# First head routed in the mixing stage, two heads' queries ahead of the expert sums

## The chip, the cores and the metric

The kernel runs on one core of one Trainium2 chip. The metric is the device time of one execution in microseconds; the median of several runs is compared.

## What is computed

One layer of a hybrid backbone over 512 latent tokens of width 1024, with 256 context tokens. After modulation and a projection come two token mixers (a bidirectional RWKV-7 scan and box pooling), merged by gates and projected; then the expert mixer, PEER, for which this is the reference:

```python
def block(xb):                                    # 128 tokens
    q = (xb @ w_q).reshape(n, PEER_HEADS, 2, PEER_HALF)           # 8 heads, 2 halves of 128
    s = jnp.einsum('nhpq,hpkq->nhpk', q, sub_keys)                # 128 keys a half
    sv, si = lax.top_k(s, PEER_TOPK)                              # 16 of 128
    cand = sv[:, :, 0, :, None] + sv[:, :, 1, None, :]
    cand_idx = si[:, :, 0, :, None] * PEER_NKEYS + si[:, :, 1, None, :]
    cs, ci = lax.top_k(cand.reshape(n, PEER_HEADS, PEER_TOPK * PEER_TOPK), PEER_TOPK)
    idx = jnp.take_along_axis(cand_idx.reshape(n, PEER_HEADS, -1), ci, axis=-1)
    gate = jax.nn.softmax(cs.astype(jnp.float32), axis=-1).astype(xb.dtype)
    ue = jnp.take(u_emb, idx, axis=0)
    act = jax.nn.gelu(jnp.einsum('nhed,nd->nhe', ue, xb), approximate=False)
    ve = jnp.take(v_emb, idx, axis=0)
    return jnp.einsum('nhe,nhed->nd', gate * act, ve)
```

So each token picks 16 rows for each of 8 heads out of 16384 rows of 2 x 1024 floats: 128 gathers for each of four tiles of 128 tokens.

## The kernel before

The stages follow each other with a barrier between them; within one, each engine has its own list of work, in a fixed order, and waits on semaphores. Two stages matter here.

**Mixing, `mix`** (L2057). For pair j the product with `wa` and the gates make `m`. Then for each token tile t = 0 to 3, TensorE makes the output product in two halves n (24 matmuls each, `split_mm`, L90: each product of two float32 is three fp32r matmuls, high x high, high x low, low x high). ScalarE squares each half (L2149), VectorE makes the normalised residual `x2` and the modulated `h2` (L2208 to L2229), and TensorE transposes `h2` of a tile one tile later (`turned`, L2234). The transposed `h2`, split into high and low, is what the queries read. The first two tiles of query weights and the keys are loaded by SyncE within this stage.

**Experts, `peer`** (L2345). One list runs over s = 0 to 31, that is tile t = s // 8 and head h = s % 8, and each s has four groups q of four rows.
- Queries of head h: two halves b, each 24 matmuls over all 512 tokens (`query`, L2658). ScalarE makes the high part of the weights (`high`), VectorE the low part (`low`, L2548), ScalarE copies the result (L2466). `score` (L2670) multiplies by the keys for all four tiles, 16 matmuls; ScalarE copies the scores (L2474 to L2480), those of tiles 1 to 3 for a store.
- Routing of s on VectorE: `best` (top 16 of each half), `pairs` (the 256 sums and their top 16), `numbers` (row numbers, and a shift of the scores); ScalarE's `exp` and VectorE's `gates` make the softmax.
- Gathers: GpSimd issues one indirect transfer for each (s, k) of 128 rows of 8 KB (L2419), as soon as the row numbers of s are there and the buffer's former row has been used: row i waits for the sum of row i - 12 in the first tile (12 buffers, 16 later).
- Group q of s: VectorE's four dot products (`dots`, L2584), ScalarE's gelu (L2491), VectorE's coefficients (L2589), ScalarE's four diagonal matrices (L2496), TensorE's weighted sums (four rows, two halves, 8 matmuls, seen as 16 in the trace, L2699).
- Order in the kernel before: the queries and scores of heads 0, 1 and 2 come ahead of the sums. In the groups of s = 0 to 4 TensorE makes the queries of head s + 3, a quarter of them (12 matmuls) behind each group; the scores of s + 2 follow the first group of s >= 1. ScalarE's `query(s + 3, 0)` stands behind its third group, `query(s + 2, 1)` and `score(s + 2)` behind the first group of s >= 1.
- In s = 0 VectorE's list is: low parts of heads 0 and 1, best, pairs and numbers of head 0, low parts of head 2, gates; then, behind the groups, (0) low(3,0), best(1), pairs(1); (1) low(3,1), numbers(1); (2) best(2); (3) low(4,0), pairs(2), numbers(2), gates(1).

Of the kernel before, what the change touches and what calls it, by code (L numbers as in the profile page):

```python
# [13 lines left out]
FP32 = mybir.dt.float32  # L14
# [6 lines left out]
P = 128  # L21
# [75 lines left out]
def build(nc, x, ctx_in, c_in, gvec_in, wmod, wrow_in, wlora_in, wpair_in, pvec_in, lora_in, wz_in, wpool_in,  # L97
# [16 lines left out]
    with top:  # L114
# [28 lines left out]
        with ExitStack() as late, ExitStack() as split:  # L143
# [9 lines left out]
            scan(nc, sb, sem, locals())  # L153
            with ExitStack() as st:
                mix(nc, st, sb, sem, locals())
# [1901 lines left out]
def mix(nc, st, sb, sem, g):  # L2057
# [21 lines left out]
    s_xs, s_hs = (s_xs0, s_xs1), (s_hs0, s_hs1)  # L2079
    with nc.Block() as block:  # L2080
# [33 lines left out]

        @block.scalar
        def _(act):
# [21 lines left out]
            for j in range(NPAIR):  # L2138
                out_high(j)
                if j + 2 < NPAIR:  # L2140
                    high(j + 2)
                m_high(j)
            act.wait_ge(s_ml, NPAIR)
            for t in range(TT):
                for n in range(2):
                    act.wait_ge(s_mix, 2 * t + n + 1)
                    if 4 * t + n:
                        act.wait_ge(s_sq, 3 * t + n)
                    act.activation(junk[:, 0:512], bank[2 + 2 * (t % 2) + n][:, :], ACT.Square,  # L2149
                                   accum_out=rs[:, t, n:n + 1]).then_inc(s_sq, 1)  # L2150
                act.wait_ge(s_v, 2 * t + 1)
# [11 lines left out]
        def _(dve):  # L2163
# [34 lines left out]
            for j in range(NPAIR):  # L2198
                out_low(j)
                merged(j)  # L2200
                if j + 2 < NPAIR:
                    low(j + 2)
                m_low(j)
            dve.wait_ge(s_bc, 32)
            for t in range(TT):
# [23 lines left out]
                dve.tensor_tensor(hn[:, t % 2, :], hn[:, t % 2, :], bc[:, 2, :], ALU.add).then_inc(s_h2, 1)  # L2229
            turned(TT - 1)  # L2230

        @block.tensor
        def _(pe):
            def turned(t):  # L2234
# [23 lines left out]
            for t in range(TT):  # L2258
                for n in range(2):
# [6 lines left out]
                    mm.then_inc(s_mix, 1)  # L2266
                if t:
# [77 lines left out]
def peer(nc, st, sb, sem, g):  # L2345
# [14 lines left out]
    rt = Router(own, sb)  # L2360
# [5 lines left out]
    ic = sb(own, "ic", [P, ICR, TOPK], U32)  # L2366
# [7 lines left out]
    own.close()  # L2374
    g["split"].close()
    uvx = sb(st, "uvx", [P, MORE, 2 * D])
    su = [sem(st, f"row{k}_landed") for k in range(RING + MORE)]
    (s_hi, s_lo, s_q, s_qc, s_s, s_sc, s_la, s_st, s_io, s_bt, s_ic, s_x, s_e, s_ch, s_ud, s_ge, s_gc, s_dg, s_vd, s_hc0, s_hc1,
     s_xr, s_ssq, s_v, s_std, s_hx, s_res, s_out) = (sem(st, n) for n in (
         "wq_hi", "wq_lo", "q_product", "q_copied", "scores", "scores_taken", "later_copied", "scores_stored",  # L2380
         "iota_made", "best_found", "numbers_set", "gates_shifted", "gates_exp", "dve_chain_p", "u_used", "gelu_done",
# [24 lines left out]
    with nc.Block() as block:  # L2406
        @block.gpsimd
        def _(pool):
            pool.iota(rt.iot[:, :], pattern=[[1, TOPK]], base=0, channel_multiplier=0,
                      allow_small_or_imprecise_dtypes=True).then_inc(s_io, 1)  # L2410
# [44 lines left out]
        def _(act):  # L2455
# [58 lines left out]
            for h in range(3):  # L2514
# [3 lines left out]
                if h == 1:  # L2518
                    exp(0)
            for s in range(NS):  # L2520
                t, h = divmod(s, HEADS)
                for q in range(len(PARTS[s])):
# [6 lines left out]
                    if q == 2 and s + 3 < HEADS:  # L2529
                        query(s + 3, 0)  # L2530
                    if h == 0 and t and q == 0:
# [9 lines left out]
        def _(dve):  # L2541
# [72 lines left out]
            dve.wait_ge(s_io, 1)  # L2614
            for b in range(2):
                low(0, b)
            for b in range(2):
                low(1, b)
            best(0)
            pairs(0)  # L2620
            numbers(0)
            for b in range(2):
                low(2, b)
            gates(0)
            for s in range(NS):
                t, h = divmod(s, HEADS)
                for q in range(len(PARTS[s])):
                    dots(s, q)
                    if s == 0 and q == 0:
                        low(3, 0)  # L2630
                    if q == 1 and s + 3 < HEADS:
# [3 lines left out]
                    if s == 0:  # L2635
                        if q == 0:
                            best(1)
                            pairs(1)
                        elif q == 1:
                            numbers(1)  # L2640
                        elif q == 2:
                            best(2)
                        else:
                            pairs(2)
                            numbers(2)
# [12 lines left out]
        def _(pe):  # L2658
# [26 lines left out]
            for h in range(3):  # L2685
# [3 lines left out]
            for s in range(NS):  # L2689
# [3 lines left out]
                for q in range(len(PARTS[s])):  # L2693
# [10 lines left out]
                    if s + 3 < HEADS:  # L2704
# [67 lines left out]
```

## Time and profile before

| | us |
|---|---|
| median of 3 runs | 2492.73 (2490.23 to 2496.62) |
| profiled execution | 2495.1 |
| its span, first to last instruction | 2493.4 |
| TensorE busy (matmul) | 1984.3, 80% |
| VectorE busy | 1677.1, 67% |
| ScalarE busy | 880.9, 35% |
| GpSimd busy | 683.8, 27% |
| indirect gathers: data moved | 536.90 MB |
| mean granted clock of TensorE | 0.924 |

The shares are means over the whole span, and stages have different limits: they say nothing on which engine sets the end in a given stretch. For that the chain of waits and the timelines are read. Times in the rows are microseconds from the span's start.

### The profile page before, as it was taken

Reading aid. Unit: us, or ns where it says so; the run is one execution under the profiler, and the core shown is the slowest. Engines: PE = TensorE matmul, PEld = TensorE weight load, DVE = VectorE, ACT = ScalarE, POOL = GpSimd, SP = SyncE. Lnnn points to the kernel's source line nnn. Section 1 sums busy time; section 2 is a strip of 40 time slices with the busy share of each in tenths; the row PEclk is TensorE's granted clock in tenths of the full one; section 3 lists DMA queues with packets and bytes.
Section 4 is the critical chain, followed back from the end, with each engine's and each line's share of the span. In section 5 each row is a group of like instructions: output and inputs, shape, how many; then the busy total and the mean of one; then the engine's idle time right before and its main releaser. Section 6 shows DMA issues by size and latency. Waiting matters only on the chain.

```text
span 2493.4 us, 37529 instructions
## 1 busy us (share of the span) xinstructions
PE 1984.3 (80%) x14489; PEld 1211.9 (49%) x14489; DVE 1677.1 (67%) x3586; ACT 880.9 (35%) x1818; POOL 683.8 (27%) x593
## 2 busy tenths in 40 slices
PE   5989947878689888978999877777777776777876
PEld 3767725666577776765455433332223322333332
DVE  4699965589035554556767777777777777777764
ACT  4666633454555453333232212121222121212221
POOL 0000020000022121003434445444444444444441
PEclk8999968989599999989999988999989999988899
DMA  6477652723353341538999999999999999999995
GB/s 244 147 256 250 233 216 81 240 68 137 129 222 130 126 156 44 193 135 348 418 420 402 393 403 414 420 421 420 419 420 420 420 420 421 420 421 421 421 421 210
DMA packets 146002, 741.81 MB, mean 298 GB/s; under 512 B 17664, under 2 KB 37152, under 8 KB 77216
## 3 DMA queue, kind: packets, MB, share of 16 engines
q0 software_dynamic: 73728, 536.90, 52.0%
q1 hardware_dynamic: 70944, 200.41, 22.6%
q8 instruction: 114, 1.87, 0.3%
q10 hardware_dynamic: 1152, 2.10, 0.2%
q14 instruction: 64, 0.52, 0.1%
HBM read 683.67 MB, written 55.69 MB: 297 GB/s over the span
## 4 chain that ended last, share of the span: by engine, by line
DMA 30%; PE 15%; DVE 5%; issue 3%; ACT 2%; POOL 1%; another core or an unknown queue 0%; DVEq 0%; ACTq 0%
DMA uv<-in_uv_in,ic 30%; PE bank L2699 12%; DVE junk L2584 2%; POOL uv L2419 1%; PE bank L92 1%; PE bank L93 1%; PE bank L94 1%; PE bank L2680 1%; ACT dg L2496 1%; DVE wql L2548 0%; ACT ge L2491 0%; ACT L2491 0%; DVE gc_ L2589 0%; ACT L2336 0%
## 5 line engine op out<-in xcount | busy, mean ns | idle before, releaser
L2699 PE MATMUL bank<-uv,dg 128*128 128x512 f32 x1664 | 801.5, 638 | 226.3 <-ACT dg L2496 222.1
L2699 PEld LDWEIGHTS bank<-uv,dg 128*128 128x128 f32 x1664 | 330.9, 204 | 686.6 <-issue 400.8
L2419 POOL DMA_INDIRECT uv<-in_uv_in,ic x416 | 480.0, 1154 | 631.9 <-PE bank L2699 549.6
L2584 DVE SCALAR_TENSOR_TENSOR junk<-uv,gr 128x1024 f32<-128x1024 f32 x416 | 509.8, 1225 | 186.9 <-DMA uv<-in_uv_in,ic 158.4
L2491 ACT ACTIVATE ge<-dt_ 128x4 f32<-128x4 f32 (+1 forms) x130 | 26.7, 205 | 945.0 <-DVE junk L2584 944.9
L2699 PE MATMUL bank<-uvx,dg 128*128 128x512 f32 x384 | 180.3, 625 | 57.8 <-ACT dg L2496 57.8
L2496 ACT ACTIVATE dg<-ident,gc_ 128x128 f32<-128x128 f32 x512 | 163.9, 390 | 34.0 <-DVE gc_ L2589 28.9
L2584 DVE SCALAR_TENSOR_TENSOR junk<-uvx,gr 128x1024 f32<-128x1024 f32 x96 | 117.7, 1226 | 59.5 <-DMA uvx<-in_uv_in,ic 56.7
L2699 PEld LDWEIGHTS bank<-uvx,dg 128*128 128x128 f32 x384 | 74.3, 198 | 163.6 <-issue 86.8
L2419 POOL DMA_INDIRECT uvx<-in_uv_in,ic x96 | 114.3, 1190 | 119.0 <-PE bank L2699 108.6
L92 PE MATMUL bank<-hx_hi,wzh 128*128 128x512 f32 x160 | 70.3, 439 | 36.8 <-DVE wzl L985 20.8
L1610 POOL TENSOR_TENSOR lvar<-lkb,ec 128x768 f32<-128x768 f32 x32 | 46.5, 1473 | 193.5 <-PE bank L1869 193.5
L926 POOL MEMSET uu<- 128x1920 f32 x4 | 6.8, 1696 | 307.0 <-POOLq L111 307.0
L92 PE MATMUL bank<-hx_hi,wh 128*128 128x512 f32 x216 | 85.2, 394 | 0.0
L93 PE MATMUL bank<-hx_lo,wh 128*128 128x512 f32 x216 | 84.3, 390 | 0.0
L94 PE MATMUL bank<-hx_hi,wl 128*128 128x512 f32 x216 | 84.0, 389 | 0.0
L2589 DVE TENSOR_TENSOR gc_<-ge,pe_ 128x4 f32<-128x4 f32 (+1 forms) x130 | 21.2, 163 | 80.8 <-ACT ge L2491 80.8
L1348 DVE TENSOR_TENSOR gm<-gz,gt 96x124 f32<-96x124 f32 (+15 forms) x62 | 55.0, 888 | 22.3 <-ACT gt L1245 21.2
L93 PE MATMUL bank<-hx_lo,wzh 128*128 128x512 f32 x160 | 66.4, 415 | 0.0
L94 PE MATMUL bank<-hx_hi,wzl 128*128 128x512 f32 x160 | 66.2, 414 | 0.0
L1589 POOL MEMSET mge<- 128x64 f32 x1 | 0.2, 157 | 238.3 <-POOLq L111 238.3
L1744 DVE TENSOR_TENSOR hst<-bank,nn 128x128 f32<-128x128 f32 x80 | 23.1, 289 | 61.5 <-PE bank L1972 61.5
(355 smaller groups left out, 3643.8 us busy)
## 6 DMA issues: line engine op xcount, KB each, us to landing
wt<-in_wrow_in SPq DMA_DIRECT2D x32, 512.0 KB, 4.8
wraw<-in_wpair_in SPq DMA_DIRECT2D x24, 512.0 KB, 3.6
pair_record<-rec SPq DMA_DIRECT2D x16, 768.0 KB, 4.7
pair_record<-rec SPq DMA_DIRECT2D x8, 1536.0 KB
xb<-pair_record SPq DMA_DIRECT2D x16, 768.0 KB, 7.4
lkb<-pair_record SPq DMA_DIRECT2D x8, 1536.0 KB
lvar<-pair_record SPq DMA_DIRECT2D x16, 768.0 KB
wm<-in_wmod SPq DMA_DIRECT2D x4, 2048.0 KB, 20.7
```

Of the source, the lines that this page charges most:

```text
L92: tensor.matmul(out, w_hi, x_hi, start=first, stop=False)
L93: tensor.matmul(out, w_hi, x_lo, start=False, stop=False)
L94: return tensor.matmul(out, w_lo, x_hi, start=False, stop=last)
L1348: ch(dve.tensor_tensor(o, gz[:, :, 0:n, u:u + 1].broadcast_to((NU, 4, n, w)), gt[b][:, :, u:u + 1, n:HB].broadcast_to((NU, 4, n, w)), ALU. ...
L1610: pool.tensor_tensor(dkb[:, d, :, w, :], kb[:, d, :, w, :], wide, ALU.mult).then_inc((s_kp, s_bp)[d], 1)
L1744: dve.tensor_tensor(hs[:, c + 1, :, :], bank[5][:, 128 * (c % 2):128 * (c % 2) + 128].rearrange("p (d v) -> p d v", d=2), nn[:, c, :, :], ...
L2419: pool.indirect_dma_start(ring(i), None, g["uv_in"], bass.IndirectOffsetOnAxis(ap=ic[:, s % ICR, k:k + 1], axis=0)).then_inc(su[row_slot[i ...
L2491: act.activation(ge[:, k0:k0 + m], dt[:, k0:k0 + m], ACT.Gelu).then_inc(s_ge, 1)
L2496: act.activation(dg[:, n % 2, k, :], ident[:, :], ACT.Copy, scale=gc[:, n % 2, k:k + 1]).then_inc(s_dg, 1)
L2584: dve.scalar_tensor_tensor(junk[:, :], ring(i)[:, 0:D], 1.0, hc[:, t % 2, :], ALU.mult, ALU.mult, accum_out=dt[:, k:k + 1]).then_inc(s_ud, 1)
L2680: mm = pe.matmul(bank[4 + t // 2][:, o:o + NKEYS], qt_[:, b, t * P:t * P + P], kt[:, 2 * h + b, :], start=True, stop=True)
L2699: mm = pe.matmul(acc(t, c)[:, :], dg[:, n % 2, k, :], ring(i)[:, D + 512 * c:D + 512 * c + 512], start=h == 0 and q == 0 and k == 0, stop= ...
```

## The change

Routing tiles (`Router`) and the row numbers `ic` are allotted ahead of the mixing stage, and GpSimd's iota is moved there. In the mixing stage, in token tile t = 2, TensorE makes behind the first half of the output product the queries of head 0 for the 128 tokens of tile 0, and behind the second half their scores; ScalarE and VectorE split the two weight tiles for it, ScalarE copies queries and scores, and VectorE runs `best(0)` behind `h2` of t = 2. In the expert stage `pairs(0)` and `numbers(0)` come behind the first low part, `exp(0)` and `gates(0)` ahead of the products, and only the queries of heads 0 and 1 stand ahead of the sums (head 0's are still made for all 512 tokens). Behind each group of s = 0 TensorE makes a whole half: (2,0), (2,1) and the scores of head 2, (3,0), (3,1). ScalarE's copies for head 2 stand behind its groups 0 and 1. VectorE runs best, pairs and numbers of head 1 behind group 0, and of head 2 behind group 3. From s = 1 on the order is that of before. Semaphore lists and the places of allocations are left out of the diff.

```diff
@@ build @@
-        with ExitStack() as late, ExitStack() as split:
+        with ExitStack() as late, ExitStack() as split, ExitStack() as route:
...
             scan(nc, sb, sem, locals())
+            rt = Router(route, sb)
+            ic = sb(route, "ic", [P, ICR, TOPK], U32)
@@ mix @@
+    rt = g["rt"]
+    q0 = rt.sc[:, 1, :, :]
+    s_io, s_qh, s_ql, s_q0, s_qc0, s_s0, s_sc0 = (sem(st, n) for n in (
+        "iota_made", "wq0_hi", "wq0_lo", "q0_product", "q0_copied", "scores0", "scores0_taken"))
...
+        @block.gpsimd
+        def _(pool):
+            pool.iota(rt.iot[:, :], pattern=[[1, TOPK]], base=0, channel_multiplier=0,
+                      allow_small_or_imprecise_dtypes=True).then_inc(s_io, 1)
@@ mix, scalar @@
+            for b in range(2):
+                act.wait_ge(s_wq[b], 16)
+                act.wait_ge(s_ya, NPAIR - 1 + b)
+                act.activation(wah[:, b, :, :], wraw[:, b, :, :], ACT.Copy).then_inc(s_qh, 1)
             act.wait_ge(s_ml, NPAIR)
             for t in range(TT):
                 for n in range(2):
...
                     act.activation(junk[:, 0:512], bank[2 + 2 * (t % 2) + n][:, :], ACT.Square,
                                    accum_out=rs[:, t, n:n + 1]).then_inc(s_sq, 1)
+                    if t == 2 and n == 0:
+                        for b in range(2):
+                            act.wait_ge(s_q0, b + 1)
+                            act.activation(q0[:, b, :], bank[b][:, 0:P], ACT.Copy).then_inc(s_qc0, 1)
+                    elif t == 2:
+                        act.wait_ge(s_s0, 1)
+                        act.activation(rt.sc[:, 0, :, :], bank[1][:, P:3 * P].rearrange("p (a k) -> p a k", a=2), ACT.Copy).then_inc(s_sc0, 1)
@@ mix, vector @@
+            for b in range(2):
+                dve.wait_ge(s_qh, b + 1)
+                dve.wait_ge(s_ya, NPAIR - 1 + b)
+                dve.tensor_tensor(wal[:, b, :, :], wraw[:, b, :, :], wah[:, b, :, :].bitcast(FP32), ALU.subtract).then_inc(s_ql, 1)
...
                 dve.tensor_tensor(hn[:, t % 2, :], hn[:, t % 2, :], bc[:, 2, :], ALU.add).then_inc(s_h2, 1)
+                if t == 2:
+                    dve.wait_ge(s_sc0, 1)
+                    rt.best(dve, ch, 0)
@@ mix, tensor @@
+            def query():
+                pe.wait_ge(s_ql, 2)
+                pe.wait_ge(s_m, NPAIR)
+                pe.wait_ge(s_hh, 2)
+                pe.wait_ge(s_hl, 2)
+                for b in range(2):
+                    for k in range(KT):
+                        mm = split_mm(pe, bank[b][:, 0:P], wah[:, b, k, :], wal[:, b, k, :], h2h[:, k, 0:P], h2l[:, k, 0:P],
+                                      k == 0, k == KT - 1)
+                    mm.then_inc(s_q0, 1)
+
+            def score():
+                pe.wait_ge(s_keys, 16)
+                pe.wait_ge(s_qc0, 2)
+                for b in range(2):
+                    o = P + NKEYS * b
+                    mm = pe.matmul(bank[1][:, o:o + NKEYS], q0[:, b, :], wor[:, :, :].rearrange("p a (h k) -> p (a h) k", k=NKEYS)[:, b, :],
+                                   start=True, stop=True)
+                mm.then_inc(s_s0, 1)
...
                     mm.then_inc(s_mix, 1)
+                    if t == 2:
+                        (query, score)[n]()
                 if t:
                     turned(t - 1)
@@ peer, scalar @@
             high(0, 0)
             high(0, 1)
-            for h in range(3):
+            exp(0)
+            for h in range(2):
                 query(h, 0)
                 query(h, 1)
                 score(h)
-                if h == 1:
-                    exp(0)
...
                     if q == 2 and s + 3 < HEADS:
                         query(s + 3, 0)
+                    if s == 0 and q < 2:
+                        query(2, q)
+                        if q == 1:
+                            score(2)
@@ peer, vector @@
-            dve.wait_ge(s_io, 1)
-            for b in range(2):
-                low(0, b)
+            dve.sem_inc(s_bt, 1)
+            low(0, 0)
+            pairs(0)
+            numbers(0)
+            low(0, 1)
+            gates(0)
             for b in range(2):
                 low(1, b)
-            best(0)
-            pairs(0)
-            numbers(0)
-            for b in range(2):
-                low(2, b)
-            gates(0)
...
                     dots(s, q)
                     if s == 0 and q == 0:
-                        low(3, 0)
-                    if q == 1 and s + 3 < HEADS:
+                        for b in range(2):
+                            low(2, b)
+                    if s == 0 and 1 <= q <= 2:
+                        low(3, q - 1)
+                    if q == 1 and 1 <= s and s + 3 < HEADS:
                         low(s + 3, 1)
...
                     if s == 0:
-                        if q == 0:
-                            best(1)
-                            pairs(1)
-                        elif q == 1:
-                            numbers(1)
-                        elif q == 2:
-                            best(2)
-                        else:
-                            pairs(2)
-                            numbers(2)
+                        if q % 3 == 0:
+                            best(1 + q // 3)
+                            pairs(1 + q // 3)
+                            numbers(1 + q // 3)
@@ peer, tensor @@
-            for h in range(3):
+            for h in range(2):
                 query(h, 0)
                 query(h, 1)
                 score(h)
...
-                    if s + 3 < HEADS:
+                    if s == 0:
+                        query(2 + q // 2, q % 2)
+                        if q == 1:
+                            score(2)
+                    elif s + 3 < HEADS:
                         query(s + 3, q // 2, range(KT // 2 * (q % 2), KT // 2 * (q % 2) + KT // 2))
```

## Rows read from the trace of the kernel before

**Rows 1.** The page's slices of 62.3 us each: GB/s that the DMA engines moved
```profile
GB/s 244 147 256 250 233 216 81 240 68 137 129 222 130 126 156 44 193 135 348 418 420 402 393 403 414 420 421 420 419 420 420 420 420 421 420 421 421 421 421 210
```

**Rows 2.** Chain of waits in order of time: start us, us, what
```profile
1204.26 8.83 PE bank L2699 x16
...
1380.23 6.87 PE bank L2699 x16
...
1438.56 16.54 DMA uv<-in_uv_in,ic
```

**Rows 3.** Tile uv (row buffers), 1132 to 1390 us: idle until (us, times); landings
```profile
  DMA uv<-in_uv_in,ic: 8.2, 4
...
DMA to landing us min/median/max: 9.4/10.9/17.3
```

**Rows 4.** Windows: us, busy (count) by engine, clock, DMA share, GB/s
```profile
1204.30:1388.90 184.60, 175.35 (x544) 96.50 (x544) 132.51 (x315) 52.46 (x125) 78.48 (x68) 0.99 1.01 413
```

**Rows 5.** Timeline of TensorE: start us, us, engine, line, operation, names, shapes, count
```profile
105.87 0.28 PE L94 MATMUL bank<-hc_hi,wl 128*128 128x256 f32 x1
105.98 0.28 PE L92 MATMUL bank<-hc_hi,wh 128*128 128x256 f32 x1
...
1066.07 1.03 PE L2241 MATMUL bank<-ident,gr 128*128 128x128 f32 x8
```

**Rows 6.** Timelines of ScalarE and VectorE, last squares of the mixing stage
```profile
1089.85 0.60 ACT L2149 ACTIVATE mf<-bank 128x512 f32<-128x512 f32 x1 [4.75 <-PE bank L94]
...
1090.57 0.16 DVE L2208 TENSOR_TENSOR rs<-rs 128x1 f32<-128x1 f32 x1 [3.90 <-ACT mf L2149]
```

**Rows 7.** Timeline of VectorE, start of the expert stage
```profile
1103.85 1.23 DVE L2548 TENSOR_TENSOR wql<-wraw,wqh 128x1024 fp32r<-128x1024 f32 x1 [2.03 <-ACT wqh L2460]
...
1121.08 0.29 DVE L2297 MAX8 sv<-sc_ 128x8 f32<-128x128 f32 x1
...
1124.87 0.43 DVE L2311 TENSOR_TENSOR cand<-sv 128x256 f32<-128x256 f32 x1
...
1149.86 1.23 DVE L2584 SCALAR_TENSOR_TENSOR junk<-uv,gr 128x1024 f32<-128x1024 f32 x1 [1.61 <-DMA uv<-in_uv_in,ic]
...
1156.02 0.16 DVE L2589 TENSOR_TENSOR gc_<-ge,pe_ 128x4 f32<-128x4 f32 x1 [4.92 <-ACT ge L2491]
...
1164.00 1.23 DVE L2584 SCALAR_TENSOR_TENSOR junk<-uv,gr 128x1024 f32<-128x1024 f32 x1
...
1189.34 0.16 DVE L2589 TENSOR_TENSOR gc_<-ge,pe_ 128x4 f32<-128x4 f32 x1 [0.27 <-ACT ge L2491]
```

**Rows 8.** Timeline of GpSimd, first gather
```profile
1131.54 2.16 POOL L2419 DMA_INDIRECT uv<-in_uv_in,ic  x1 [28.71 <-DVE ic L2327]
```

**Rows 9.** Timeline of ScalarE, start of the expert stage
```profile
1126.78 0.60 ACT L2466 ACTIVATE qt_<-bank 128x512 f32<-128x512 f32 x1 [4.88 <-PE bank L94]
...
1132.40 0.60 ACT L2466 ACTIVATE qt_<-bank 128x512 f32<-128x512 f32 x1 [4.07 <-PE bank L94]
...
1135.14 0.60 ACT L2480 ACTIVATE later<-bank 128x512 f32<-128x512 f32 x1 [0.23 <-PE bank L2680]
...
1149.80 0.60 ACT L2466 ACTIVATE qt_<-bank 128x512 f32<-128x512 f32 x1 [7.49 <-DMA x_dram<-xt]
...
1154.48 1.28 ACT L2491 ACT_TABLE_LOAD   x1
```

**Rows 10.** Timeline of TensorE: last query matmul ahead of the sums; head 0's sums
```profile
1145.95 0.40 PE L94 MATMUL bank<-o_hi,wql 128*128 128x512 f32 x1
...
1156.67 8.82 PE L2699 MATMUL bank<-uv,dg 128*128 128x512 f32 x16 [2.83 <-ACT dg L2496]
...
1170.17 8.83 PE L2699 MATMUL bank<-uv,dg 128*128 128x512 f32 x16 [1.88 <-ACT dg L2496]
...
1181.63 7.03 PE L2699 MATMUL bank<-uv,dg 128*128 128x512 f32 x16
...
1191.29 7.03 PE L2699 MATMUL bank<-uv,dg 128*128 128x512 f32 x16
```

More of the change, by code:

```diff
@@ L2359, in peer @@
     own = ExitStack()
-    rt = Router(own, sb)
+    rt, ic = g["rt"], g["ic"]
     wh = sb(own, "wqh", [P, 2, KT, P], F32R)
@@ L2365, in peer @@
     uv = sb(own, "uv", [P, RING, 2 * D])
-    ic = sb(own, "ic", [P, ICR, TOPK], U32)
     gc = sb(own, "gc_", [P, 2, GR])
@@ L2374, in peer @@
     own.close()
+    g["route"].close()
     g["split"].close()
@@ L2377, in peer @@
     su = [sem(st, f"row{k}_landed") for k in range(RING + MORE)]
-    (s_hi, s_lo, s_q, s_qc, s_s, s_sc, s_la, s_st, s_io, s_bt, s_ic, s_x, s_e, s_ch, s_ud, s_ge, s_gc, s_dg, s_vd, s_hc0, s_hc1,
+    (s_hi, s_lo, s_q, s_qc, s_s, s_sc, s_la, s_st, s_bt, s_ic, s_x, s_e, s_ch, s_ud, s_ge, s_gc, s_dg, s_vd, s_hc0, s_hc1,
      s_xr, s_ssq, s_v, s_std, s_hx, s_res, s_out) = (sem(st, n) for n in (
          "wq_hi", "wq_lo", "q_product", "q_copied", "scores", "scores_taken", "later_copied", "scores_stored",
-         "iota_made", "best_found", "numbers_set", "gates_shifted", "gates_exp", "dve_chain_p", "u_used", "gelu_done",
+         "best_found", "numbers_set", "gates_shifted", "gates_exp", "dve_chain_p", "u_used", "gelu_done",
          "coefficients", "diagonal_made", "v_used", "h2_loaded0", "h2_loaded1", "x2_loaded", "peer_squares", "peer_ms",
@@ L2408, in _ @@
         def _(pool):
-            pool.iota(rt.iot[:, :], pattern=[[1, TOPK]], base=0, channel_multiplier=0,
-                      allow_small_or_imprecise_dtypes=True).then_inc(s_io, 1)
             for i in range(TT * SLOTS):
```

## The prediction

> **What bounds the kernel now.** I read the page's slices first, then the chain of waits, and then the waits, landings and timelines of the stretch that the change touches. The GB/s line [rows 1] tempts to a quick answer: from slice 19 (1184 us) to the end the transfers run near 420 GB/s, so the last stage looks bound by the row gathers. The chain of waits corrects that for the first third of the stage. From 1204.26 us, where head 1's sums start, past 1380.23 us, where head 5's start, every link of the chain is on TensorE, ScalarE or VectorE; the first gather stands in it at 1438.56 us [rows 2]. From there to the end the gathers lead. So the kernel has three parts here: the mixing stage (to 1102.8 us), bound by TensorE; the start of the expert stage (to 1438 us), bound by a chain through TensorE, ScalarE and VectorE; and the rest, bound by gathers.
>
> Two more views say that the gathers don't lead before 1390 us, though the queues are busy. Between 1132 and 1390 us a row lands 10.9 us (median) after its issue, and VectorE's dot products waited for a landing only 4 times, 8.2 us in all [rows 3], which are the first four rows; none waited later. In 1204.3 to 1388.9 us TensorE is busy for 175.35 of 184.60 us [rows 4]: heads 1 to 4 carry two query products each beside their sums, 44.0 us a head (1204.26 to 1380.23, four heads). A ring of 12 row buffers ties each gather to the weighted sum twelve rows back. So what moves the end is the instant at which head 1's sums start, call it H (1204.26 us): from H on the work of all engines is the same in both kernels, row for row. The change acts on H alone, in two terms: how much longer the mixing stage takes, and how much later or earlier after the stage's start H falls.
>
> **Term 1, the mixing stage.** It gains, within token tile t=2, 48 query matmuls for the 128 tokens of tile 0 (2 halves x 8 x 3) and 4 score matmuls; ScalarE gets two weight copies, two query copies and one score copy, VectorE two subtractions and the first head's selection ("best").
> - TensorE: no row has an fp32r matmul of 128 columns. With 256 columns they follow each other every 0.12 us, and 8 fp32 transposes of 128 columns take 1.03 us, 0.13 us each [rows 5]. Half of the first is 0.06 us. I take 0.10 us, between, nearer to the transposes, as each of these matmuls also brings a new weight load. So 48 x 0.10 = 4.8 us (2.9 to 6.2), and 4 x 0.13 = 0.5 us for the scores. A gain is excluded: matmuls are added and none is removed.
> - All of it is on the path: ScalarE's squares of t=3 had waited 4.75 us for TensorE and VectorE 3.90 us for those squares [rows 6]; the queries sit before the second half of t=2.
> - The Trainium skill ("TensorE: Matmul & The Clock Gate", Back-to-back issue gap) gives about 81 ns a matmul at 128 columns in a stream of loads and matmuls. By it, as an estimate, the queries take 3.9 us, 0.9 less than I take; no row here shows it.
> - "best" takes 3.8 us (1121.08 to 1124.87) [rows 7]. It comes behind t=2's h2, into the 3.90 us for which VectorE sat idle [rows 6]; t=3 comes 0.5 us later still by the scores, and ScalarE's score copy costs up to 0.5 us. I put the excess at 0; without that cover it would be 3.8.
> - The weight copies and subtractions run while TensorE does t=0's products: nothing. The iota moves to an idle GpSimd: nothing. On SyncE's queue nothing is moved.
> Term 1: +5.3 us (3.4 to 7.2).
>
> **Term 2, from the expert stage's start (1102.8 us, where GpSimd's wait of 28.71 us begins [rows 8]) to H.** All times below are on the clock of the kernel before, without term 1. The queries of head 0 are still all computed, so TensorE's work is unchanged: three heads' queries ahead of the sums become two, and head 0's sums carry four halves (heads 2 and 3) in place of two. What can change is TensorE's idle time.
> - First gather: the low part of half 0 ends at 1105.1, and from the start of the pairs (1124.87) [rows 7] to the first gather (1131.54) [rows 8] were 6.7 us. So the first gather starts near 1111.8 instead of 1131.54: 19.8 us earlier; numbers and shift end with it. The low part of half 1 now waits behind that, to 1112.95, and costs TensorE 0.4 us.
> - Head 0, first four sums. The copies of head 1's scores ended at 1135.74 (1135.14 + 0.60), now 1136.1. ScalarE then loads Gelu's table; from such a load to the sums took 2.19 us (1154.48 to 1156.67) [rows 9, 10]. The fourth row's dot product, which waited for its landing, started at 1149.86 [rows 7]; 19.8 us earlier it is off this path. So the sums start at 1138.3, not 1156.67: 18.4 us earlier. ScalarE stood idle until 1149.80, though TensorE's product had ended at 1146.35 (1145.95 + 0.40) [rows 9, 10], 3.45 us that the profile doesn't explain; I don't carry it over.
> - Second four. VectorE leaves the first coefficients at 1137.65 (0.65 before the sums, as 1156.02 to 1156.67) and now has, before the next dot products, two low parts (2.4), best (3.8), pairs, numbers and shift (6.7): 12.9 us, to 1150.5. From the start of four dot products to their sums took 6.17 us (1164.00 to 1170.17) [rows 7, 10]. Sums at 1156.7, not 1170.17: 13.5 earlier. TensorE, done with the first four sums (8.83) and query half (2,0) (5.62, the distance of two query copies on ScalarE [rows 9]), has idled 4 us.
> - Third four. After an idle time of 1.9 us or more a group of sums takes 8.83 us, not 7.03 [rows 10]; so 1165.5, with query half (2,1) 1171.1. Now the scores of head 2 follow at once, and gelu stands behind their copies in ScalarE's order: 3.35 us from the query copy to the last score copy (1132.40 to 1135.74) and 2.2 us for the table load up to the sums [rows 9]. 1176.6, not 1181.63: 5.0 earlier.
> - Last four. Sums 8.83 us, query half (3,0) 5.62: 1191.1. ScalarE's order now puts the copy of that half and the high part of the next head's weights (1.55 us, from 1149.80) ahead of gelu; gelu to sums 0.9. They start at 1193.6, not 1191.29: 2.3 later. In the kernel before, half (3,0) was complete one group earlier.
> - H. Before, from the last coefficients (1189.34) to H were 14.92 us [rows 2, 7]. VectorE now has best there (+3.8) and a low part less (-1.2): 17.5 us. The coefficients come at 1192.95, so H is 1210.5: 6.2 us later. TensorE ends its own work of head 0 at 1208.0, so VectorE's chain decides, not TensorE.
> Term 2: +6.2 us (+2.6 if the second and third groups run in 7.03 us; up to +9.7 if a stall of 3.5 us like the one before 1149.80 falls into this chain).
>
> What the early start brings is thus spent within head 0: 18.4, 13.5, 5.0, then -2.3 and -6.2. The queue has less to carry per time in head 0, and the gathers get ahead, but from H on each is again bound to the sums.
>
> The Trainium skill ("ScalarE: Activation LUTs", What ACT_TABLE_LOAD costs) gives about 1283 ns for a load and another 1380 ns of draining. The rows have the load at 1.28 us, and 0.26 us after its end VectorE already multiplies Gelu's result (1156.02) [rows 7, 9]; the row decides. With the draining the load that now stands before the third sums would make term 2 larger by 1.4 us.
>
> **Sum.** 5.3 + 6.2 = 11.5 us. The profiled execution took 2495.1 us (its span 2493.4), so it would be 2506.6 us; the median of the runs is 2492.73 us, 2.4 us lower, and on that footing I forecast 2504.5 us, 0.46% slower.
>
> **Rivals.**
> 1. Faster, because the gathers bound the whole stage: if the stage's length were set by the bytes from the first gather to the last, the end would follow the first gather, -19.8 + 5.3 = -14.5 us: 2478 us. For it: 420 GB/s in nearly all slices. Against it: landings of 10.9 us with no dot product waiting, and dips to 402 and 393 GB/s from 1309 to 1434 us, where gathers wait for sums [rows 1, 3]. It decides from the point at which dot products of heads 1 to 4 wait for landings. Chance 0.12.
> 2. About the same: the sums after idle times run at the full clock (7.03 us), and a 128-column matmul takes 0.06 us. Then 3.4 + 2.6 = 6.0 us: 2499 us. Chance 0.20.
> 3. Slower still: ScalarE's stall returns in head 0's chain, now that ScalarE leads twice in it, or best overruns into t=3: +3.5 to +3.8, 2508 us. Chance 0.20.
> 4. The change doesn't do what it says: the low part or the weights' transfer keep VectorE from the row numbers, and the first gather gains little. Since H hangs on TensorE, ScalarE and VectorE, H would still be late: about 2504 us. Within the forecast's chance.
>
> **How the numbers follow.** Forecast 0.48, rival 3 0.20, rival 2 0.20, rival 1 0.12. A difference under 0.3% (7.5 us) can't be told from none. The forecast's own range is 2500 to 2508, of which the part under +7.5 us (2500.2) is small; so slower 0.67 (forecast and rival 3, less 0.01), same 0.20, faster 0.13. The range leaves rival 1 out and takes in the others: 2493 to 2512 us, where 2512 is all upper bounds (7.2 + 9.7 = 16.9, 2509.6) with 2 us for the spread of runs.
>
> **What would show it.** The squares of t=3 about 5 us later; the first gather 14 us earlier (near 1117 us); head 0's groups of sums first early, then late; H near 1216 us; 44.0 us a head from there; the same distance from H to the end, 1289 us. Transfers below 420 GB/s within head 0. It would be wrong if TensorE's idle time before the third and fourth groups were missing, or if the distance from H to the end shrank, which would be rival 1.

## The result, and the profile after

| | before | changed |
|---|---|---|
| median of the runs, us | 2491.63 (4 runs) | 2512.43 (2507.83 to 2526.92, 4 runs) |
| ratio | | 1.008, 95% interval 1.006 to 1.010 |
| profiled execution, us | 2495.1 | 2507.83 |
| its span, us | 2493.4 | 2506.1 |
| TensorE busy, us | 1984.3 | 2023.0 |

The change makes the kernel 0.8% slower. Five more rounds on another occasion gave 1.0077 (1.0053 to 1.010). The slices of the page of the changed kernel, to be laid beside [rows 1]:

```profile
GB/s 243 146 258 250 230 215 86 230 70 136 126 221 138 117 163 73 170 158 358 302 420 408 389 414 409 420 420 420 420 420 421 420 420 420 420 420 421 422 421 222
```

The slice from 1190 us carries less than before (302, where [rows 1] has 418); the five behind it differ by at most 11. In head 0 the row buffers now fill early, and the gathers wait for sums: GpSimd stands 13.88 us ahead of its gather at 1189.05. The timeline of ScalarE (ACT), GpSimd (POOL), VectorE (DVE) and TensorE (PE) over the start of the expert stage, in order of time (start us, us, engine, line, operation, in brackets the idle time before it and what ended it), beside [rows 7 to 10]:

```profile
1107.81 2.00 ACT L2509 ACTIVATE wqh<-wraw 128x1024 fp32r<-128x1024 f32 x2 [1.62 <-PEq L111]
...
1116.71 2.16 POOL L2468 DMA_INDIRECT uv<-in_uv_in,ic  x1 [125.73 <-DVE ic L2378]
...
1135.40 1.23 DVE L2636 SCALAR_TENSOR_TENSOR junk<-uv,gr 128x1024 f32<-128x1024 f32 x1 [3.85 <-DMA uv<-in_uv_in,ic]
...
1143.90 0.38 ACT L2526 ACTIVATE later<-bank 128x256 f32<-128x256 f32 x1 [3.78 <-DMA scores_dram<-later]
...
1144.99 1.28 ACT L2540 ACT_TABLE_LOAD   x1
...
1147.17 9.12 PE L2745 MATMUL bank<-uv,dg 128*128 128x512 f32 x16 [6.58 <-ACT dg L2545]
...
1165.44 8.52 PE L2745 MATMUL bank<-uv,dg 128*128 128x512 f32 x16 [3.53 <-ACT dg L2545]
...
1179.61 0.60 ACT L2515 ACTIVATE qt_<-bank 128x512 f32<-128x512 f32 x1 [11.82 <-PE bank L94]
...
1185.14 8.83 PE L2745 MATMUL bank<-uv,dg 128*128 128x512 f32 x16 [2.84 <-ACT dg L2545]
...
1199.63 0.60 ACT L2515 ACTIVATE qt_<-bank 128x512 f32<-128x512 f32 x1 [13.66 <-PE bank L94]
...
1201.30 0.16 DVE L2641 TENSOR_TENSOR gc_<-ge,pe_ 128x4 f32<-128x4 f32 x1 [10.35 <-ACT ge L2540]
...
1201.95 8.83 PE L2745 MATMUL bank<-uv,dg 128*128 128x512 f32 x16 [2.35 <-ACT dg L2545]
...
1219.98 8.55 PE L2745 MATMUL bank<-uv,dg 128*128 128x512 f32 x16 [3.59 <-ACT dg L2545]
```

The first gather comes 14.8 us earlier than in [rows 8] and the first sums 9.5 us earlier than in [rows 10]; the second 4.7 us earlier, the third 3.5 us later, the fourth 10.7 us later, and H (the start of head 1's sums, 1219.98) 15.7 us later. The lead is used up in the course of one head. Ahead of the third and fourth groups ScalarE waits 11.82 and 13.66 us for a query half of TensorE, and its gelu stands behind that copy. The chain of waits (start us, us, what) has the form of [rows 2] from there, shifted, and comes to its first gather at 1453.43 us in place of 1438.56:

```profile
1219.98 8.55 PE bank L2745 x16
...
1245.28 7.13 PE bank L2745 x16
...
1453.43 16.37 DMA uv<-in_uv_in,ic
```

The mixing stage, by ScalarE's squares of the output product (t=2 first and second half, t=3 first and second half), beside [rows 6]:

```profile
1071.79 0.60 ACT L2164 ACTIVATE mf<-bank 128x512 f32<-128x512 f32 x1 [0.54 <-PE bank L94]
...
1082.65 0.60 ACT L2164 ACTIVATE mf<-bank 128x512 f32<-128x512 f32 x1 [5.27 <-PE bank L94]
...
1089.43 0.60 ACT L2164 ACTIVATE mf<-bank 128x512 f32<-128x512 f32 x1 [0.97 <-PE bank L94]
...
1094.88 0.60 ACT L2164 ACTIVATE mf<-bank 128x512 f32<-128x512 f32 x1 [4.75 <-PE bank L94]
```

For every kernel below three distances are given, so that what happened ahead of the mixing stage's squares drops out: **mix**, from ScalarE's first square to its first weight copy of the expert stage (L2460 of before, the stage's start); **H**, from there to the first sum of head 1; **end**, from there to the end of the span. The first gather is counted from the stage's start too.

| kernel | first square at | mix | first gather | first sums | H | end | ratio of the timed runs |
|---|---|---|---|---|---|---|---|
| before | 1050.0 | 52.7 | 28.9 | 54.0 | 101.6 | 1289.1 | |
| before, again | 1052.6 | 52.6 | 28.5 | 53.0 | 100.5 | 1286.1 | |
| changed | 1049.2 | 58.6 | 8.9 | 39.4 | 112.2 | 1286.1 | 1.008 |
| changed, again | 1056.7 | 58.6 | 8.9 | 39.4 | 112.3 | 1286.4 | 1.0077 |
| first gather held | 1053.7 | 58.6 | 16.9 | 38.1 | 111.5 | 1288.4 | 1.0074 |
| two score buffers | 1056.5 | 58.6 | 8.9 | 35.6 | 109.2 | 1284.9 | 1.0051 |
| order alone | 1050.8 | 52.7 | 29.8 | 45.9 | 118.3 | 1286.6 | 1.0081 |
| early, three heads ahead | 1050.9 | 58.6 | 8.9 | 54.9 | 102.4 | 1286.9 | 1.003 |
| early, head 1 routed ahead | 1056.6 | 58.6 | 8.9 | 54.4 | 96.1 | 1286.3 | 0.9992 |
| head 1 routed ahead | 1059.6 | 52.6 | 29.7 | 53.3 | 95.3 | 1289.7 | 0.9979 |
| early, routed, two buffers | 1055.1 | 58.6 | 8.9 | 49.6 | 90.0 | 1284.9 | 0.9973 |
| routed, two buffers | 1049.3 | 52.7 | 29.7 | 50.9 | 95.1 | 1289.8 | 0.998 |

Between two profiles of one kernel, mix repeats to 0.1 us and H to 1.1 us, while the end distance differed by up to 3.0 us and the first square by 7.5 us. The first square lies between 1049.2 and 1059.6 us over all twelve profiles, in a part that no kernel here changed.

### The profile page after: what moved, and what is told of

It reads as the page before. It is cut to its first block, busy times and chain, and to the rows that moved or that the text cites. A ratio compares the mean times of both kernels' runs of the same rounds, so it can differ in the third digit from the quotient of the medians.

```text
span 2506.1 us, 37647 instructions
## 1 busy us (share of the span) xinstructions
PE 2023.0 (81%) x14541; PEld 1226.5 (49%) x14541; DVE 1677.7 (67%) x3588; ACT 883.5 (35%) x1823; POOL 688.5 (27%) x593
## 4 chain that ended last, share of the span: by engine, by line
DMA 29%; PE 15%; DVE 5%; issue 3%; ACT 2%; POOL 1%; DVEq 0%; ACTq 0%
DMA uv<-in_uv_in,ic 16%; DMA uvx<-in_uv_in,ic 13%; PE bank L2745 13%; DVE junk L2636 2%; POOL uv L2468 1%; DMA scores_dram<-later 1%; POOL uvx L2468 1%; ACT dg L2545 1%; PE bank L92 1%; PE bank L94 1%; PE bank L2726 1%; PE bank L93 1%; DVE wql L2600 0%; ACT ge L2540 0%; ACT L2540 0%
## 5 line engine op out<-in xcount | busy, mean ns | idle before, releaser
L2745 PE MATMUL bank<-uv,dg 128*128 128x512 f32 x1664 | 817.3, 649 | 205.8 <-ACT dg L2545 205.6
L2745 PEld LDWEIGHTS bank<-uv,dg 128*128 128x128 f32 x1664 | 337.2, 208 | 675.5 <-issue 401.8
L2745 PE MATMUL bank<-uvx,dg 128*128 128x512 f32 x384 | 200.5, 682 | 54.0 <-ACT dg L2545 53.7
L2745 PEld LDWEIGHTS bank<-uvx,dg 128*128 128x128 f32 x384 | 82.1, 220 | 172.2 <-issue 99.2
L2468 POOL DMA_INDIRECT uvx<-in_uv_in,ic x96 | 120.0, 1250 | 131.1 <-PE bank L2745 119.7
```

Source lines behind the costliest of these rows:

```text
L2468: pool.indirect_dma_start(ring(i), None, g["uv_in"], bass.IndirectOffsetOnAxis(ap=ic[:, s % ICR, k:k + 1], axis=0)).then_inc(su[row_slot[i ...
L2745: mm = pe.matmul(acc(t, c)[:, :], dg[:, n % 2, k, :], ring(i)[:, D + 512 * c:D + 512 * c + 512], start=h == 0 and q == 0 and k == 0, stop= ...
```

## The experiments

### The changed kernel again

No edit.

> The changed kernel unaltered, for its spread and as the mate of the others. Theory (the stage's start is a chain through TensorE, ScalarE and VectorE, and the end follows H, the start of head 1's sums): the mixing stage 5.1 us longer, H 15 to 16 us later than 1204.3, the end 12 to 21 us later than the kernel before, 1.005 to 1.008. If the single time of 2526.9 us was a property of the kernel, times above 2520 come again; if of one execution, they don't.

Measured: 2515.22 us beside 2495.0, 1.0077 (1.0053 to 1.010), 2510.27 to 2520.91 in 6 runs. All distances are those of the first profile; a time of 2526.9 us didn't come back.

### Each part by itself

`early_three` keeps the mixing stage and the early `pairs`, `numbers`, `exp` and `gates` of head 0 and puts the rest back. On the changed kernel, first TensorE's list, then VectorE's (ScalarE's in the same way):

```diff
-            for h in range(2):
+            for h in range(3):
...
-                    if s == 0:
-                        query(2 + q // 2, q % 2)
-                        if q == 1:
-                            score(2)
-                    elif s + 3 < HEADS:
+                    if s + 3 < HEADS:
...
-                        if q % 3 == 0:
-                            best(1 + q // 3)
-                            pairs(1 + q // 3)
-                            numbers(1 + q // 3)
+                        if q == 0:
+                            best(1)
+                            pairs(1)
+                        elif q == 1:
+                            numbers(1)
+                        elif q == 2:
+                            best(2)
+                        else:
+                            pairs(2)
+                            numbers(2)
```

> One part alone: head 0 is still routed in the mixing stage and its gathers still start early, but three heads' queries stand ahead of the sums and head 0's groups have the old order. Theory: the stage starts 5.1 us later; head 0's sums start as before relative to it (54 us after), so H is at most 5.1 us later than 1204.3 and at best 1.6 (if the 3.5 us stall of ScalarE ahead of the first sums doesn't come back): 2493 to 2497 us beside 2491.6, ratio 1.001 to 1.002. Rival (the gathers bound the stage from their first): the end follows the first gather, 14.8 us earlier: 2477 us, 0.994.

`order_alone` is the kernel before with the expert stage's new order, and nothing in the mixing stage. It has the hunks above the other way round, the first of them:

```diff
-            for h in range(3):
+            for h in range(2):
...
+                    if s == 0:
+                        query(2 + q // 2, q % 2)
+                        if q == 1:
+                            score(2)
+                    elif s + 3 < HEADS:
```

> The other part alone: the mixing stage is that of the kernel before, head 0 is routed in the expert stage, but two heads' queries stand ahead of the sums and heads 2 and 3 within head 0's. Theory: the first gather stays at 1131.5; first sums near 1152 (the fourth row lands at 1150), then 18.3, 19.7, 16.8 and 18.0 us a group as in the changed kernel: H near 1225, 20 us later than before: 2511 us, 1.008, so that all of the changed kernel's loss lies in the order. Rival (gathers bound): no change in the first gather, so 2492 us, 1.000.

Measured: `early_three` 2502.62 us, 1.003 (1.0016 to 1.0043); `order_alone` 2515.52 us, 1.0081 (1.0059 to 1.0102), both beside 2495.0. The order alone costs as much as the whole change: H comes 17.3 us later than the mean of the two profiles of before (118.3 against 101.1). The early routing takes 6.2 us off that (118.3 to 112.2) and costs 5.9 in the mixing stage, so it is worth nothing within this order. What it takes off is a wait for rows: in `order_alone` the chain of waits to the first sums holds 9.9 us of a gather, and its first sums come 6.5 us later from the stage's start (45.9 against 39.4). Which item of the new order costs what was not run by itself; that is read from the timelines alone. The rival, that the end follows the first gather, asked for 0.994 and 1.000.

`early_three` came out 7.6 us slower, above the 1.001 to 1.002 expected. The mixing stage took 5.9 us more, not 5.1, and H (102.4) didn't come nearer to the stage's start than before (101.6 and 100.5), though the rows were there: no dot product waited for a landing between 1130 and 1400 us. ScalarE's timeline shows what it met in their place:

```profile
1145.75 0.39 ACT L2526 ACTIVATE later<-bank 128x256 f32<-128x256 f32 x1 [3.89 <-DMA scores_dram<-later]
...
1161.20 0.38 ACT L2526 ACTIVATE later<-bank 128x256 f32<-128x256 f32 x1 [5.36 <-DMA scores_dram<-later]
```

Before the copies of heads 1 and 2 of scores for the later tiles ScalarE stands 3.9 and 5.4 us until the store of the head before has landed, as there is one buffer for them. The kernel before has this wait as well, ahead of head 2's copy, in its second profile:

```profile
1155.02 0.38 ACT L2477 ACTIVATE later<-bank 128x256 f32<-128x256 f32 x1 [4.22 <-DMA scores_dram<-later]
```

### The first gather held back

```diff
             for i in range(TT * SLOTS):
...
+                if i == 0:
+                    pool.wait_ge(s_q, 2)
```

> The changed kernel with one more wait: GpSimd issues the first gather only when TensorE has finished both halves of head 0's queries, near 1124 in place of 1116.7, 7 us later. Head 0's first sums wait for ScalarE, not for rows (the fourth row's dot product started 11 us before Gelu), so the theory has H and the end where the unheld kernel has them, within 2 us, 1.000 of it. Rival (gathers bound): all 7 us come out at the end, 1.003 above the unheld kernel.

Measured: 2514.36 us, 1.0074 (1.0053 to 1.0095), on the same chip as 2515.22 for the unheld kernel. The first gather starts 16.9 us into the stage in place of 8.9:

```profile
1129.21 1.13 POOL L2470 DMA_INDIRECT uv<-in_uv_in,ic  x1 [131.95 <-PE bank L94]
```

8 us of the gathers' lead are worth nothing: H is 0.8 us earlier, not later, since the wait for the store shrinks from 3.8 to 2.6 us. In this order the gathers are not the bound.

### The kernel before again

> The kernel before unaltered, one more profile. The stages ahead of the mixing stage's first squares took between 1049.2 and 1056.7 us in the six profiles so far, in a part that no kernel changed. If that is spread, this one has its first squares anywhere in that range, and from there everything at the same distance as in the first profile: 52.7 us to the expert stage, 101.6 to H (within 4, for ScalarE's stall ahead of the first sums), 1289 to the end.

Measured: 2493.56 us once. First squares at 1052.6, the distances as in the table: H 100.5, end 1286.1, 3 us less than in the first profile. The 3 us by which the changed kernel's end distance was shorter is thus within what two profiles of one kernel differ by; no effect is shown.

### A second buffer for the later tiles' scores

Odd heads use the idle result tile. The main lines of the edit:

```diff
+    s_so = (s_st, sem(st, "scores_stored1"))
+    lat = (later, res[:, 0:6 * NKEYS].rearrange("p (t n) -> p t n", t=TT - 1))
...
-                if h:
-                    act.wait_ge(s_st, 16 * h)
-                act.activation(later[:, 0, :], bank[4][:, 256:512], ACT.Copy).then_inc(s_sc, 1)
+                if h >= 2:
+                    act.wait_ge(s_so[h % 2], 16 * (h // 2))
+                act.activation(lat[h % 2][:, 0, :], bank[4][:, 256:512], ACT.Copy).then_inc(s_sc, 1)
...
```

> The changed kernel with a second buffer for the scores of the later tiles, so that ScalarE doesn't wait for the store of head 0's scores to land (3.8 us in front of Gelu in the changed kernel). Theory (that stall is the part of term 2 that was not foreseen, and ScalarE's chain to the first sums is carried on to H): first sums 3.8 us earlier, H 108 to 109 us behind the stage's start in place of 112.2, the end 3 to 4 us earlier: 1.006 of the kernel before. Rival (TensorE or the later groups of head 0 take the stall up): H unchanged, 1.0077.

Measured: 2510.88 us beside 2497.42, 1.0051 (1.0034 to 1.0068). First sums 3.8 us earlier from the stage's start, H 3.1 us:

```profile
1147.34 0.38 ACT L2529 ACTIVATE xt<-bank 128x256 f32<-128x256 f32 x1
...
1148.56 1.28 ACT L2543 ACT_TABLE_LOAD   x1
...
1150.75 7.13 PE L2750 MATMUL bank<-uv,dg 128*128 128x512 f32 x16 [2.83 <-ACT dg L2548]
```

The stall ahead of the first sums is carried to H nearly whole, as a chain through one engine after the other would.

### Head 1 routed ahead of the sums

From this chain follows another order: three heads' queries ahead, and VectorE, idle meanwhile, makes best, pairs and numbers of head 1 before the first dot product; head 2's are spread over head 0's groups as in every later head.

```diff
             for b in range(2):
                 low(2, b)
+            best(1)
+            pairs(1)
+            numbers(1)
...
-                    if s == 0:
-                        if q == 0:
-                            best(1)
-                            pairs(1)
...
-                    elif s + 2 < NS and q > 0:
+                    if s + 2 < NS and q > 0:
                         (best, pairs, numbers)[q - 1](s + 2)
```

ScalarE makes `exp(1)` ahead of `score(2)`. Once with head 0 routed in the mixing stage:

> Head 0 routed in the mixing stage, three heads' queries ahead of the sums, and head 1's whole routing (best, pairs, numbers, exp) also ahead of them, on an idle VectorE; head 2's is spread over head 0's groups. Theory: head 0's groups are then bound by TensorE, 9.9 us each, and H comes 91 us (without stalls on stores) to 98 us behind the stage's start, which is 5.9 us later: the end 0 to 5 us before that of the kernel before, 0.998 to 1.000. Rival (the gathers take over once TensorE's chain is shorter): dot products wait for landings in heads 1 to 4, and the distance from H to the end grows by what H gained.

and once on the kernel before:

> The same order, but with no work in the mixing stage: head 0 is routed in the expert stage as before, gathers start at 1131.5. Theory: first sums as before (the fourth row lands at 1150), then TensorE-bound groups: H 91 to 96 us behind the stage's start, 6 to 10 us earlier than before with nothing paid for it: 2482 to 2486 us, 0.996 to 0.998. Rival (the gathers become the bound, since they start as late as before): dot products wait for landings within heads 0 and 1, H gains less than 5 us, or H to the end grows beyond 1289 us, ratio 0.999 to 1.000.

Measured, beside 2497.42: 2496.89 us, 0.9992 (0.9983 to 1.0001) with the early routing, 2491.81 us, 0.9979 (0.997 to 0.9989) without. H fell to 96.1 and 95.3. TensorE's second to fourth groups of head 0 and the first of head 1 (H), with the early routing:

```profile
1182.32 7.03 PE L2738 MATMUL bank<-uv,dg 128*128 128x512 f32 x16
1191.98 7.03 PE L2738 MATMUL bank<-uv,dg 128*128 128x512 f32 x16
1201.64 7.03 PE L2738 MATMUL bank<-uv,dg 128*128 128x512 f32 x16
1211.30 7.03 PE L2738 MATMUL bank<-uv,dg 128*128 128x512 f32 x16
```

They are 9.66 us apart, with no idle time before them: TensorE-bound, as expected. The first group of head 0, behind 7.65 us of idle time, is an exception: it took 10.06 us, and the second started 12.7 us after it. And here the rival begins to come true. The waits of the two kernels in 1130 to 1400 us, first with the early routing, then without (engine and line that waited, what for: us in total, times, longest us):

```profile
DVE junk L2632 <- DMA uv<-in_uv_in,ic: 2.0, 2, 1.2
ACT later L2526 <- DMA scores_dram<-later: 8.5, 2, 4.8
```

```profile
DVE junk L2584 <- DMA uv<-in_uv_in,ic: 26.3, 26, 1.8
ACT later L2477 <- DMA scores_dram<-later: 3.3, 1, 3.3
```

With gathers from 29.7 us into the stage 26 dot products wait for landings; with gathers from 8.9 us 2 do. The early routing is still not worth its 5.9 us here: H falls no further with it (96.1 against 95.3), and the timed runs are 5.1 us slower.

### The same with two buffers

The edits of the last two sections together.

> The order with both heads routed ahead of the sums, head 0 in the mixing stage, and a second buffer for the scores of the later tiles, so that ScalarE's two waits for the store to land (8.5 us together) are gone. Theory (ScalarE and TensorE set H, rows are there in time as the gathers start 9 us into the stage): H 90 to 92 us behind the stage's start in place of 96.1, end 4 to 5 us earlier than without the second buffer: 0.997 to 0.998 of the kernel before. Rival (gathers have become the bound): dot products wait for landings, H to the end grows from 1286 by the same 4 to 5 us, 0.999.

> The same with nothing in the mixing stage. Without the second buffer 26 dot products already waited for landings, 26 us in all, and one wait of ScalarE for the store (3.3 us) is left. Theory (with gathers from 29 us into the stage the rows are now the bound): the wait for the store goes, but dot products wait more, and the end stays within 2 us: 0.997 to 0.998. Rival (ScalarE still leads): H and the end 3 us earlier, 0.9965.

Measured, beside 2496.97: 2490.19 us, 0.9973 (0.9962 to 0.9983) with the early routing; 2492.0 us, 0.998 (0.9971 to 0.9989) without. Both beat both kernels, the kernel before by 0.3 and 0.2%. With the early routing H falls by another 6.1 us to 90.0. Without it the first sums come earlier by 2.4 us, but H stays (95.1). The chain of waits ahead of H (1197.12) holds two gathers there (start us, us, what):

```profile
1141.63 19.48 DMA uv<-in_uv_in,ic
...
1170.70 24.24 DMA uv<-in_uv_in,ic
```

With the early routing it holds none. From H to 1390 us it is the same (the first line of each view has the shares by line; first without the early routing, then with it):

```profile
by line: PE bank L2696 35.5%; DMA uv<-in_uv_in,ic 22.8%; DVE junk L2587 7.5%; issue 6.7%; PE bank L2677 3.7%; ACT L2336 2.6%; ACT L2494 2.6%; PE bank L94 1.9%; PE bank L92 1.9%; PE bank L93 1.9%; DVE wql L2551 1.9%; ACT dg L2499 1.3%; DVE s
...
1261.29 21.10 DMA uv<-in_uv_in,ic
1292.21 23.17 DMA uv<-in_uv_in,ic
```

```profile
by line: PE bank L2743 48.7%; DVE junk L2635 8.4%; issue 5.8%; PE bank L2724 4.8%; PE bank L94 4.3%; PE bank L92 4.1%; PE bank L93 4.1%; ACT L2387 3.4%; ACT L2543 3.4%; DVE wql L2599 2.6%; DVE si L2352 1.6%; DVE si L2349 1.6%; DVE sc L2350 
```

VectorE's waits for landings without the early routing, in 1130 to 1400 us (us in total, times, longest us):

```profile
DVE junk L2587 <- DMA uv<-in_uv_in,ic: 28.6, 28, 2.5
```

So the early routing takes 5.1 us off H against 5.9 of mixing stage, and on these two alone it doesn't pay. The end distance is another 4.9 us shorter with it (1284.9 against 1289.8), which fits the gathers in the one chain and not in the other, but is one profile each where two of one kernel differed by 3. In the timed runs it is 1.8 us faster, with overlapping intervals: that it pays here is not shown. What is shown is how much its worth hangs on the order around it. With the early routing the timed runs were 7.6 us slower in the order of before, 0.3 us faster in the new order, 5.1 us slower with head 1 routed ahead, and 1.8 us faster with a second buffer as well.

## Why the prediction came out as it did

The direction held, and so did the picture of a chain through TensorE, ScalarE and VectorE that uses up the lead within head 0. The size was underestimated, by one wait that the sum left out and one low part that it took off. Forecast +11.8 us on the median, measured +20.8, with the median 0.4 us above the top of the range given. The first pair of spans differs by 12.7 us, close to the 11.5 summed up; that is luck, as an end distance 3.0 us shorter stood against a term 2 that was 4.4 us too small. By steps:

**The mixing stage.** Forecast +5.3 us, measured 58.62 - 52.68 = 5.94. The queries cost 5.42 us (first to second square of t=2: 1082.65 - 1071.79 = 10.86, before 5.44), 0.113 us a matmul where I took 0.10; two of the matmuls show the pace:

```profile
1074.00 0.27 PE L93 MATMUL bank<-o_lo,wah 128*128 128x128 f32 x1
1074.11 0.28 PE L94 MATMUL bank<-o_hi,wal 128*128 128x128 f32 x1
```

TensorE's weight loads were busy throughout that stretch (5.40 of 5.40 us from 1071.6 us, at a granted clock of 1.00). The Trainium skill ("TensorE: Matmul & The Clock Gate", LDWEIGHTS (loading the stationary operand)) has a weight load at about P / 1.2 ns for P columns, which as an estimate gives 107 ns for these 128. The measured pace of a load and its matmul is 6 ns above it. Against the 81 ns of the Trainium skill (same title, Back-to-back issue gap), which the prediction weighed, the measured 113 ns decide. "best" fitted under the cover, 0.9 us before it ended.

**First gather and first sums.** Forecast 19.8 us nearer to the stage's start: measured 20.0 (28.86 to 8.90). First sums forecast 35.6 us behind the start, measured 39.4. This is the step that failed: the path to the first sums, from head 1's score copies over the table load, leaves out that the first of those copies waits until the store of head 0's scores has landed. The changed kernel issued it at 1127.27 us and the copy behind it ran at 1143.90, 3.78 us after ScalarE was ready for it, with the profile's chain giving 16.61 us to the store:

```profile
1127.27 16.61 DMA scores_dram<-later
```

In the kernel before this store went out ahead of the first gather, and nobody waited for it; the next one, issued behind the first gathers, was waited for in the second profile. Starting the gathers earlier puts them in front of head 0's store. `order_alone` has the changed kernel's order with late gathers, and bears this out: head 0's store, issued 9.6 us ahead of the first gather, landed in 4.3 us, and the copy of head 1's scores didn't wait. In `gather_held`, where it was issued 2.5 us behind the first gather, it took 15.4 us. Rival 3 had such a stall of ScalarE with about this price, but in another place and with no cause. Whether the 3.45 us ahead of 1149.80 [rows 9], from which it was taken, come from the same transfers stays open: they stood ahead of a query copy, which waits for no store, and the second profile of before has none there.

**Second to fourth groups.** Forecast distances 18.4, 19.9 and 17.0 us; measured 18.3, 19.7 and 16.8. ScalarE's order (scores of head 2 and a table load ahead of gelu, then a query copy and a weight copy ahead of it) and VectorE's routing of head 1 behind the first group fit what was taken for them from the rows of before. No run changes one of them alone.

**H.** From the last coefficients to H forecast 17.5 us, measured 18.68 (1201.30 to 1219.98). Here I subtracted a low part (1.2 us) which in fact stays: the one that stands behind group 3 is head 4's, in both kernels. H in all: forecast 107.7 behind the stage's start, measured 112.2: 3.8 by the store and 1.2 by the low part, less 0.5 by the groups.

**From H on.** Forecast unchanged; in the first pair of profiles it was 3.0 us shorter, which the second profile of before shows to be spread. With the means of the two profiles of either kernel (before: H 101.1, end 1287.6) the traces give 5.9 + 11.2 - 1.4 = +15.7 us, at the lower edge of the interval of the timed runs (+15 to +25 us). What of the timed difference lies above that is open: the first square varies by 10 us between executions, and there are two traces of either kernel.

**Rival 1** (gathers bound the whole stage) is refuted for this order by `gather_held` and `order_alone`, but not for every order: in `before_routed_two`, whose gathers begin 29.7 us in, two gathers stand in the chain ahead of H, and H doesn't come nearer to the stage's start than 95 us. **Rival 2** failed by both its parts: every group of head 0 in the changed kernel took 8.5 us or more, and the 128-column matmul took 0.11 us. The prediction's own rule, 8.83 us behind 1.9 us of idle time or more, doesn't hold in other kernels, as the last section shows. **Rival 4** didn't occur: `best` and the row numbers were on time.

## What to carry to other kernels

A transfer that starts earlier is worth what its first consumer can use: here the sums behind the rows were tied to ScalarE's and VectorE's order within one head, and moving another head's query product and whole routing steps into it cost 17 us of H, or 10 with the early start. Before moving work into a pipelined loop, write down each engine's list for one turn and look for the item that stands ahead of the one that the next engine waits for. When a stream of large gathers is moved forward, look at the small stores and loads that shared the queue's idle time, and at who waits for their landing.

## What the runs showed of the hardware that was not expected

- 128-column fp32r matmuls with a new weight load each follow at 0.113 us, 256-column ones at 0.12 us and 512-column ones at 0.23 us: going from 256 columns to 128 saved almost nothing.
- A store of 384 KB that is issued behind the first gathers was waited for until 16.6 us after its issue; ahead of them the same store landed in 4.3 us (`order_alone`). With the gathers held back by 8 us, still 2.5 us ahead of it, the wait shrank only from 3.8 to 2.6 us.
- That a group of sums runs slower after an idle time is no rule of its idle time alone. In the changed kernel the third group took 8.83 us behind 2.84 us of idle time, at a mean granted clock of 0.81; in `order_alone` the third group took 7.13 us behind 2.83 us, at 1.00. In `before_routed_two` the first group took 7.13 us behind 3.67 us, again at 1.00, where [rows 10] had 8.82 behind 2.83 at 0.81. What decides between the two stays open (first `order_alone`, then `before_routed_two`):

```profile
1188.66 7.13 PE L2697 MATMUL bank<-uv,dg 128*128 128x512 f32 x16 [2.83 <-ACT dg L2496]
```

```profile
1152.92 7.13 PE L2696 MATMUL bank<-uv,dg 128*128 128x512 f32 x16 [3.67 <-ACT dg L2499]
```
